# Alternating the products of a pair's two heads in the linear attention and in the retention

## The edit

The scores and the state products of the linear attention go chunk by chunk over both heads where they went head by head. In the retention both heads' scores are taken first, alternating; two side steps follow; then both heads' value products and both heads' state products, alternating; the other four side steps follow these. VectorE makes both masks one after the other and then takes its six side steps.

```diff
+                sb_ = [p.bank(("scores", ci, hl)) for hl in range(2)]
+                for j in range(4):
+                    js = slice(j * 128, (j + 1) * 128)
+                    for hl in range(2):
+                        if j == 0:
+                            p.claim(("scores", ci, hl))
+                        ps = slice(hl * 64, hl * 64 + 64)
+                        p.mm(PB[sb_[hl]][:, js], KM[ps, js], QM[ps, js], j == 0, j == 3,
                              ("scores", ci, hl) if j == 3 else None)
...
-                for hl in range(2):
-                    ps = slice(hl * 64, hl * 64 + 64)
-                    for n in range(8):
-                        ns = slice(n * 64, (n + 1) * 64)
+                for n in range(8):
+                    ns = slice(n * 64, (n + 1) * 64)
+                    for hl in range(2):
+                        ps = slice(hl * 64, hl * 64 + 64)
                         p.mm(PB[OB[hl]][:, ns], ST[ps, n, hl * 128:(hl + 1) * 128], QBs[ci % 2][ps, ns], False,
                              d == 1 and n == 7, ("o", ci, hl) if n == 7 else None)
...
+            halves = [(hl, slice(hl * 64, hl * 64 + 64)) for hl in range(2)]
+            sc = [p.bank(("rsc", pr, hl)) for hl in range(2)]
+            for ch in range(4):
+                cs = slice(ch * 128, (ch + 1) * 128)
+                for hl, ps in halves:
+                    if ch == 0:
+                        p.claim(("rsc", pr, hl))
+                    p.mm(PB[sc[hl]][:, cs], K3[ps, pr, cs], Q3[ps, pr, cs], ch == 0, ch == 3,
+                         ("rsc", pr, hl) if ch == 3 else None)
+            p.step()
+            p.step()
+            p.claim(("ret", pr))
+            for ch in range(4):
+                cs = slice(ch * 128, (ch + 1) * 128)
+                for hl, ps in halves:
+                    h = 2 * pr + hl
+                    p.wait_ge(*dve("rsc", pr, hl))
                     p.mm(PB[ob][ps, cs], V3[:, ch, h * 64:(h + 1) * 64], SMs[hl][:, cs], ch == 0, False)
+            p.wait_ge(*dve("states"))
+            for ch in range(1, 4):
+                cs = slice(ch * 128, (ch + 1) * 128)
+                for hl, ps in halves:
                     p.mm(PB[ob][ps, cs], RS[ps, ch - 1, pr, hl * 64:hl * 64 + 64], QD[ps, pr, cs], False, ch == 3,
                          ("ret", pr, hl) if ch == 3 else None)
-                p.step()
+            for _ in range(4):
                 p.step()
...
                 v.free(("rsc", pr, hl))
-                v.step()
-                v.step()
+            for _ in range(6):
                 v.step()
```

More of the change, by code:

```diff
@@ L1556, in gla_pe @@
                 p.wait_ge(*dve("qm", ci))
-                for hl in range(2):
-                    b = p.bank(("scores", ci, hl))
-                    p.claim(("scores", ci, hl))
-                    ps = slice(hl * 64, hl * 64 + 64)
-                    for j in range(4):
-                        js = slice(j * 128, (j + 1) * 128)
-                        p.mm(PB[b][:, js], KM[ps, js], QM[ps, js], j == 0, j == 3,
+                sb_ = [p.bank(("scores", ci, hl)) for hl in range(2)]
[6 more added lines that the diff above has]
+                        p.mm(PB[sb_[hl]][:, js], KM[ps, js], QM[ps, js], j == 0, j == 3,
                              ("scores", ci, hl) if j == 3 else None)
@@ L3015, in heads_pe @@
             p.inuse.append(ob)
[L3016 to L3024, removed]
-                p.step()
[L3026 to L3030, removed]
+            halves = [(hl, slice(hl * 64, hl * 64 + 64)) for hl in range(2)]
[15 more added lines that the diff above has]
+                    p.wait_ge(*dve("rsc", pr, hl))
                     p.mm(PB[ob][ps, cs], V3[:, ch, h * 64:(h + 1) * 64], SMs[hl][:, cs], ch == 0, False)
-                p.wait_ge(*dve("states"))
-                for ch in range(1, 4):
-                    cs = slice(ch * 128, (ch + 1) * 128)
+            p.wait_ge(*dve("states"))
+            for ch in range(1, 4):
+                cs = slice(ch * 128, (ch + 1) * 128)
+                for hl, ps in halves:
                     p.mm(PB[ob][ps, cs], RS[ps, ch - 1, pr, hl * 64:hl * 64 + 64], QD[ps, pr, cs], False, ch == 3,
                          ("ret", pr, hl) if ch == 3 else None)
-                p.step()
+            for _ in range(4):
                 p.step()
```

## The program it belongs to

```python
# linear attention, for each direction and head (512 tokens, 8 chunks of 64)
a = einsum('bhntk,bhnsk->bhnts', qc * exp(bcum - b_mid), kc * exp(b_mid - bcum))   # scores
a = where(mask, a, 0.0)
o = (einsum('bhnts,bhnsv->bhntv', a, vc)
     + einsum('bhntk,bhnkv->bhntv', qc * exp(bcum), s_prev))                      # states

# retention, for each head (512 tokens, 4 chunks of 128)
scores = einsum('bhncd,bhnsd->bhncs', qf, kf) * intra_decay[:, None]
intra = einsum('bhncs,bhnse->bhnce', scores, vf)
inter = einsum('bhncd,nbhde->bhnce', qf * q_decay[:, None, :, None], r_prev)
return (intra + inter).reshape(bsz, n_h, s_len, d)
# afterwards a layer norm over each head's 64 values
```

## Baseline

| | |
|---|---|
| median of three runs | 3237.35 us |
| the profiled execution's own time, its span | 3237.46 us, 3235.4 us |
| mean granted TensorE clock | 0.95 |
| TensorE busy | 3016.5 us (93%) |
| VectorE busy | 2146.1 us (66%) |
| chain that ended last: TensorE, VectorE, ScalarE | 81%, 12%, 3% |
| linear attention in the span | about 209 to 330 us |
| retention in the span | about 1838 to 1913 us |

### One profiled run, no edit

How to read it: one execution, slowest core, us unless ns; L and a number is a source line. 1 busy time by engine, 2 the same in 40 slices (tenths; PEclk the granted TensorE clock), 3 DMA queues, 4 the chain that set the end, 5 groups by cost and what they waited for, 6 DMA issues and landing times.

```text
span 3235.4 us, 37069 instructions
## 1 busy us (share of the span) xinstructions
PE 3016.5 (93%) x13842; PEld 2399.1 (74%) x13842; DVE 2146.1 (66%) x2427; ACT 1639.9 (51%) x1933; POOL 261.2 (8%) x234
## 2 busy tenths in 40 slices
PE   6988889999999999999979978999998988999998
PEld 3866667777777777777758746888887765888887
DVE  5556579999999999999965443533456556443445
ACT  3232348787788877888743213422334236432334
POOL 1055700000000000001000000000000000000000
PEclk8998979999999999999989978999999988999999
DMA  6245669999999999999953212333232210323220
GB/s 216 76 129 188 233 254 365 375 365 370 376 377 375 365 371 375 372 376 366 364 177 117 72 52 80 96 89 103 90 111 72 85 53 1 91 91 101 89 65 27
DMA packets 225085, 643.10 MB, mean 199 GB/s; under 512 B 20054, under 2 KB 38516, under 8 KB 224036
## 3 DMA queue, kind: packets, MB, share of 16 engines
q1 hardware_dynamic: 207984, 577.70, 49.8%
q0 software_dynamic: 12816, 51.39, 5.7%
q10 hardware_dynamic: 4100, 11.59, 1.0%
HBM read 608.10 MB, written 32.51 MB: 198 GB/s over the span
## 4 chain that ended last, share of the span: by engine, by line
PE 81%; DVE 12%; ACT 3%; issue 2%; DMA 1%; DVEq 0%; ACTq 0%; SPq 0%; POOLq 0%
PE ps L272 78%; PE ps L288 3%; DVE arena L203 2%; DVE arena L192 2%; DVE arena L199 1%; ACT wunits L464 1%; DVE ring_r L472 1%; ACT arena L237 1%; DVE arena L211 1%; DVE arena_r L203 1%; DVE arena L215 1%; DMA arena<-in_ctx 1%; DVE H L192 0%; DMA sum_scratch<-arena 0%; DVE arena_r L472 0%
## 5 line engine op out<-in xcount | busy, mean ns | idle before, releaser
L472 DVE TENSOR_TENSOR ring_r<-ring,wunits 128x1024 fp32r<-128x1024 f32 x795 | 949.6, 1219 | 649.6 <-ACT wunits L464 626.1
L464 ACT ACTIVATE wunits<-ring 128x1024 fp32r<-128x1024 f32 x795 | 834.7, 1054 | 810.8 <-PE ps L272 782.6
L272 PE MATMUL ps<-arena_r,wunits 128*128 128x512 f32 (+1 forms) x3552 | 1111.5, 395 | 16.4 <-DVE arena_r L192 8.4
L272 PE MATMUL ps<-wunits,arena_r 128*128 128x512 f32 x3520 | 992.4, 399 | 6.5 <-DVE arena_r L192 6.5
L272 PEld LDWEIGHTS ps<-arena_r,wunits 128*128 128x128 f32 x3552 | 671.6, 190 | 165.7 <-issue 15.8
L272 PEld LDWEIGHTS ps<-wunits,arena_r 128*128 128x128 f32 x3520 | 659.3, 189 | 152.1 <-DVE arena_r L192 8.3
L272 PE MATMUL ps<-arena_r,ring_r 128*128 128x512 f32 (+1 forms) x1776 | 695.6, 392 | 0.0
L272 PE MATMUL ps<-ring_r,arena_r 128*128 128x512 f32 x1280 | 410.7, 391 | 0.0
L272 PEld LDWEIGHTS ps<-arena_r,ring_r 128*128 128x128 f32 x1776 | 337.4, 190 | 70.8
L472 DVE TENSOR_TENSOR arena_r<-arena,wunits 128x1024 fp32r<-128x1024 f32 x240 | 285.2, 1222 | 16.6 <-ACT wunits L464 8.5
L464 ACT ACTIVATE wunits<-arena 128x1024 fp32r<-128x1024 f32 x240 | 254.4, 1061 | 65.5 <-PE ps L272 63.6
(11 more groups left out here) (173 smaller groups left out, 1893.6 us busy)
## 6 DMA issues: line engine op xcount, KB each, us to landing
ring<-in_w_gu SPq DMA_DIRECT2D x382, 512.0 KB, 8.5
ring<-in_w_down SPq DMA_DIRECT2D x170, 512.0 KB, 6.2
arena<-in_w_gu SPq DMA_DIRECT2D x146, 512.0 KB
arena<-in_w_down SPq DMA_DIRECT2D x94, 512.0 KB
ring<-in_w_ada SPq DMA_DIRECT2D x48, 512.0 KB
ring<-in_ffn_w_gate SPq DMA_DIRECT2D x44, 512.0 KB, 3.7
ring<-in_ffn_w_up SPq DMA_DIRECT2D x44, 512.0 KB, 3.7
ring<-in_ffn_w_down SPq DMA_DIRECT2D x40, 512.0 KB, 3.6
```

Of the source, the lines that this page charges most:

```text
L272: ins = self.e.matmul(o, l_, r_, start=start, stop=stop, skip_group_check=True)
L464: q.inc(q.e.activation(h, raw, ACT.Copy), (st.tag, "hi", i))
L472: q.inc(q.e.tensor_tensor(lo, raw, h.bitcast(F32), ALU.subtract), (st.tag, "lo", i))
```

## Measured

The kernel needs nearly the same time, 0.32% less.

The changed kernel takes 3227.81 us (median of 8 runs, 3223.74 to 3230.64); the kernel before, in 8 runs, 3237.62 us (3233.83 to 3243.3). The ratio is 0.9968 with a 95% interval of 0.9958 to 0.9979: about 10 us, or 0.3%, faster. The profiled execution took 3227.87 us, its span is 3225.9 us, its mean granted clock 0.952.

The account below looks back on a forecast made before the run. It took alternating TensorE and VectorE work as the path, with weight loads bounding the linear attention. The retention's 4.4 us, with the linear attention about 4.9 us, gave 3232.5 us, range 3223 to 3238.

Parts of the forecast that it names:

- the forecast side: Whole kernel: faster than before, at 3232.5 us; faster by over 0.2% was given a chance of 0.38.
- a time within 0.2% of the kernel before: Whole kernel: the outcome that the change moves the time by at most 0.2% either way, chance 0.55.
- The step that failed: Linear attention: weight loads, about 102 ns each, bound scores and state products, so alternating heads gains 0 to 1 us.
- The other way: Linear attention: both halves' loads overlap too, halving scores and state products; about 9 us more, 3224 us, no separate chance.
- The retention term of 4.4 us: Retention: a pair's path falls from 6.8 to 6.0 us; 0.8 us for each of three pairs, about 2 for the first.
- The product term: Retention: both heads' 28 value and state product records, twice 1.88 us before, overlap and take about 2.0 us.
- The part of the regrouping: Retention: both masks together take 1.4 us, while the products now stand ahead of the norm's variance, 0.9 us.
- The loss of 0.9 us a pair: Retention: if value products don't overlap, 1.7 us more precede each variance, net loss 0.9 a pair; about 3240 us.

## Afterwards

### Why the prediction was right on the side and too small in size

The main cause of the measured gain is the alternation in the retention. With the retention alone changed the kernel took 3229.72 us against 3237.78 (ratio 0.9978, 0.9968 to 0.9987), with the linear attention alone 3236.43 us (0.9996, 0.9987 to 1.0005), with both 3227.81 against 3237.62 (0.9968). With the retention in the new order but its heads not alternating it took 3236.17 us beside 3239.18 (0.9994, 0.9985 to 1.0003). Not all of the time is placed: the retention's own stage became 5.2 us shorter where the run time fell by 8.1.

- **The forecast of 3232.5 us, range 3223 to 3238.** The time, 3227.81 us, lies in the range and on the forecast side, but the gain of about 10 us is twice the 4.9 us forecast, and a time within 0.2% of the kernel before, which it held likeliest (0.55), did not come.
- **The step that failed: "if loads still go one after the other, the linear attention gains next to nothing; I expect 0 to 1 us there".** The prediction took 102 ns a weight load as a bound that alternation would not move. It moved: sixteen state products went from 3.39 to 2.00 us and eight of scores from 1.71 to 1.16 us at the full clock, with the loads at 58 ns on average. TensorE reached the output projection, behind the linear attention, 7.3 us earlier. The trace before had a hint, four chunk updates of alternating halves in 1.13 us where the scores' rate gave 1.71, and a plain sign: at 216.11 us the second head's first load of scores begins 1 ns behind the first head's sixth. That the loads are busy nearly all the time does not say that the two halves share one path. The Trainium skill (TensorE: Matmul & The Clock Gate, Part 3, The mechanism) has a weight load pulled ahead of products in flight when it goes to rows that are not in conflict, or to the background weight buffer. Loads did run beside products here, in both kernels (busy 3.25 of 3.31 us before, 1.86 of 1.93 after). What the alternation changed is that two loads, one for each half, now begin 7 ns apart.
- **What the linear attention brought in the end, 1.4 us, is near the forecast 0 to 1 us by luck.** The forecast had it for another reason, loads that go one after another. Its lead was lost in the output projection, whose second half of weights goes into buffers that GpSimd frees after its rotation table and a store. GpSimd starts that table behind turns of TensorE that came only 4.0 us earlier, and it freed the buffers 3.3 us earlier; TensorE stood ready 7.3 us earlier, and after the change the chain of waits runs through GpSimd and the fetch for some 50 us, where before it ran through VectorE and TensorE. With GpSimd's table left out, the same alternation was worth 7.5 us (3245.70 to 3238.16). In the trace of the change the output projection and what follows up to the experts took 9.8 us more: 5.1 us in which TensorE waited for those weights, and 4.7 us more of busy time at a lower mean granted clock (0.79 against 0.82). Why the weights then took longer to land (16.05 us of ScalarE's waiting, and 4.59 for the next piece, against 10.46 and none) was not tried.
- **"The other way, loads of the two halves overlap too, ... about 9 us more, 3224 us".** The mechanism came true, the way to the price did not. Scores fell to 0.68 and state products to 0.59 of their time, not to half, and the price was added up on TensorE alone, without asking what the output projection waits for next. That 3227.81 us came within 4 us of it is in part luck.
- **The retention term of 4.4 us was mis-sized.** With the retention alone changed its stage became 5.2 us shorter, 73.2 after 78.4. (The trace of the whole change shows 6.4 us, but 1.9 of them fell in the turns ahead of the first pair, which ran at a granted clock of 1.00 where they had run at 0.67.) The forecast counted the scores at 1.7 us, as if they did not overlap. With the scores head by head the stage took 75.4 us, so what the forecast had counted brought 3.0 us, and the scores' alternation, which it had put at nothing, 2.2. The product term was right: 28 records in 1.94 us, as forecast, where they had taken twice 1.8. The forecast also took the full clock. In the third pair both traces ran at about 0.6, and it gained 2.1 us instead of 0.8; the fourth gained nothing, as its window ran at 0.76 before and 0.67 after.
- **The part of the regrouping was read right on the whole.** The prediction set the shorter mask waits against products that now stand ahead of the norm's variance. With the new order and no alternation the stage took 79.5 us against 78.4, and the kernel was a draw. The loss of 0.9 us a pair that it named for products without overlap did not show as such: against the kernel before, the first two pairs gained 1.0 us, the third was level, and the fourth lost 2.1 us at a granted clock of 0.59 against 0.76. That kernel is no clean test of it either, as TensorE overlapped its two heads where they met: 28 records took 2.6 us, between the 3.6 one after the other and the 1.9 alternating.
- **What the times do not settle.** From the first S5 product on the program is unchanged, yet its part took between 1317.6 and 1322.4 us over the eight traces. Of the 9.5 us between the spans before and after, 4.7 lie there, and nearly all of them are the granted clock: 348 records behind the retention took 1.8 us less (0.79 against 0.77), and 206 records later on 2.6 us less (0.86 against 0.77). The same 206 records were as short with the linear attention alone, with the retention alone, and with the linear attention changed and the table left out. Whether the changes favour that pattern or it fell so by chance, no run here tells.

### What to carry to other kernels

Products that use only half of the partitions, or half of the output columns, are worth alternating between the halves even where their weight loads look like the limit: here the mean time of a load fell from 102 to 58 ns. Before a gain on the busiest engine is booked, follow the next stage's inputs back to whoever frees their buffers: 7 us gained on TensorE, busy for 106 of the stage's 121 us, came out as 1.4 us, in the main because GpSimd, busy for 8% of the span, held four buffers at that point. And freeing buffers early is not free either: here it made the kernel 7.9 us slower, most likely because transfers that had been held back then competed with the ones that were needed first. Before a difference of a few microseconds is put down to a change, compare the granted clock over records that the change leaves alone; here it moved 206 of them by 2.6 us.

### What the runs showed of the hardware

- Weight loads into the two partition halves overlap with each other: 32 loads of 128 columns took 3.25 us one half after the other and 1.86 us alternating, both at granted clock 1.00. After, two loads begin 7 ns apart and such a pair every 112 ns; before, one began every 112 ns, apart from the place where the second head follows the first: there three loads of each head ran side by side, which is why 32 took 3.25 us.
- In float32, alternating products of 64 partitions, each with 128 weight columns and 64 moving columns, ran at 1.93 us for sixteen against 3.31, a factor of 1.7 and not 2.
- The overlap does not need alternation in the program where the halves meet: with the second head's products right behind the first's, its first began beside the first head's fifth, and 28 records took 2.6 us where two separate runs of 14 took 1.8 us each.
- After TensorE had waited 6.1 us for the norm, its granted clock was 0.61 over the next run of products in two variants of the retention, a mean over its two levels (0.50 is 1.2 GHz, 1.00 is 2.4 GHz). About the same products took 9.94 us there and 6.21 us at 1.00, so a saving in products is worth more behind a wait.
